# One encoder layer on eight cores: HGRN's level products in blocks of 32 tokens, the sample's products with operands swapped

## The edit

The products of HGRN's levels are cut into diagonal blocks of 32 tokens: 16 of 32 x 32 for the four heads at level 0 and where m is 16 or less, 8 of 32 x 32 at m = 32, 4 of 64 x 64 at m = 64; the sample's 64 x 64 product becomes two of 32 x 32. The sample's HGRN output and its cross-attention values are computed with operands swapped: the 16 token columns (a window of 32) become the loaded side, the 128 features the moving side, each head's result lies on its own 32 partitions, and one copy by ScalarE, one transpose on TensorE and further copies bring it back. The sample's end-state product moves from the middle of the cross attention to just ahead of MO, which now waits for all four copies of the values at once and no longer for the end states. GpSimd adds the squared blocks 1 and 2 of x to block 0, VectorE sums 4 to 7 into block 3 and adds the two sums. The last output is stored in parts of 1, 3 and 4 rows, where it was 2, 3 and 3. Two pairs of semaphores are also merged (left out here).

```diff
@@ -130,7 +130,7 @@
-LAST_ROWS = (slice(0, 2), slice(2, 5), slice(5, 8))
+LAST_ROWS = (slice(0, 1), slice(1, 4), slice(4, 8))
 LAST_PART = {"MV": 1, "V": MT, "I": MT, "K": 2, "F": 2}
@@ -369,7 +369,7 @@
-            return SQ[:, 1 + (kb - 1) % 3 if kb else 0, :]
+            return SQ[:, (0, 1, 2, 3, 1, 2, 1, 2)[kb], :]
@@ -519,6 +519,13 @@
+        def sample_window(h):
...
+            return min(h, HEADS - 2) * NQ
...
+        def sample_rows(h):
+            return 32 * h + h * NQ - sample_window(h)
@@ -563,6 +570,13 @@
+            def xsq(kb):
+                if kb in (1, 2):
+                    pool.wait_ge(S["x_sq"], kb + 1)
+                    if kb == 2:
+                        pool.wait_ge(S["x_early"], 1)
+                    pool.tensor_tensor(SQ[:, 0, :], SQ[:, 0, :], sqx(kb), ALU.add).then_inc(S["x_early"], 1)
@@ -803,7 +817,7 @@
                 pe.wait_ge(S["landed_small"], 16)
-                pe.wait_ge(S["x_acc"], KB - 1)
+                pe.wait_ge(S["x_acc"], KB - 3)
                 for g, (t0, t1) in enumerate(FEATS):
@@ -925,12 +940,22 @@
                 k, q = (KL, QL) if n else (KO, QO)
+                m = LEVELS[n - 1] if n else 1
                 for h in range(HEADS):
-                    cols = slice(h * OWN, (h + 1) * OWN)
-                    last = pe.matmul(PS[:, 2 + n % 2, cols], k[:, cols], q[:, cols], start=True, stop=True)
-                if n == 0 or LEVELS[n - 1] < NQ:
-                    last = pe.matmul(PS[0:HEADS * NQ, 4 + n % 2, 0:HEADS * NQ], k[:, OWP:OW], q[:, OWP:OW],
-                                     start=True, stop=True)
+                    if m == 64:
+                        keys, at = slice(h * OWN, h * OWN + m), slice(h * OWN + m, (h + 1) * OWN)
+                        last = pe.matmul(PS[0:m, 2 + n % 2, at], k[:, keys], q[:, at], start=True, stop=True)
+                        continue
+                    for b in range(0, 4, 2 if m == 32 else 1):
+                        t = h * OWN + 32 * b
+                        at = t + 32 if m == 32 else t
+                        last = pe.matmul(PS[32 * b:32 * b + 32, 2 + n % 2, at:at + 32], k[:, t:t + 32], q[:, at:at + 32],
+                                         start=True, stop=True)
+                if n == 0 or m < NQ:
+                    for b in range(HEADS * NQ // 32):
+                        at = slice(32 * b, 32 * b + 32)
+                        t = slice(OWP + 32 * b, OWP + 32 * b + 32)
+                        last = pe.matmul(PS[at, 4 + n % 2, at], k[:, t], q[:, t], start=True, stop=True)
                 last.then_inc(S["hg_lev"], 1)
@@ -963,26 +988,32 @@
                 pe.wait_ge(S["landed_state"], 16)
-                hg_out_sample(0)
+                for h in range(HEADS):
+                    at = sample_window(h)
+                    pe.matmul(PS[32 * h:32 * h + 32, 6, 0:P], AS[0:HEADS * NQ, at:at + 32], IM[0:HEADS * NQ, h, :],
+                              start=True, stop=False)
+                for h in range(HEADS):
+                    at = OWP + sample_window(h)
+                    last = pe.matmul(PS[32 * h:32 * h + 32, 6, 0:P], QO[:, at:at + 32], S0[:, h, :],
+                                     start=False, stop=True)
+                last.then_inc(S["hg_o"], 1)
             def hg_out_rest():
-                hg_out_sample(2).then_inc(S["hg_o"], 1)
...
-            def hg_out_sample(first):
-                for h in range(first, first + 2):
-                    q, qs = own_cols(QO, h)
-                    cols = slice(h * NQ, (h + 1) * NQ)
-                    pe.matmul(PS[:, 6, cols], IM[0:HEADS * NQ, h, :], AS[0:HEADS * NQ, cols], start=True, stop=False)
-                    last = pe.matmul(PS[:, 6, cols], S0[:, h, :], qs, start=False, stop=True)
-                return last
...
+                pe.wait_ge(S["hg_oc"], 1)
+                pe.transpose(PS[:, 6, P:2 * P], DD[:, 0:P], ident).then_inc(S["hg_o"], 1)
...
                     cols = slice(h * P, (h + 1) * P)
-                    pe.matmul(PS[:, 7, cols], KdT[:, h, :], I[:, MT - 1, cols], start=True, stop=True)
-                pe.matmul(PS[:, 1, :], KdS, IM[0:HEADS * NQ, :, :].rearrange("p h c -> p (h c)"),
+                    last = pe.matmul(PS[:, 7, cols], KdT[:, h, :], I[:, MT - 1, cols], start=True, stop=True)
+                last.then_inc(S["hg_kd2"], 1)
...
+            def hg_end_sample():
...
+                pe.matmul(PS[:, 0, :], KdS, IM[0:HEADS * NQ, :, :].rearrange("p h c -> p (h c)"),
                           start=True, stop=True).then_inc(S["hg_kd2"], 1)
@@ -1059,11 +1090,17 @@
                 pe.wait_ge(S["cr_pT"], b + 1)
-                for h in range(2 * b, 2 * b + 2) if b < 2 else range(HEADS):
+                if b == 2:
                     for t in range(2):
-                        w = cpT[:, h, t * P:(t + 1) * P] if b < 2 else cpT[:, HEADS, t * P + 32 * h:t * P + 32 * h + NQ]
-                        out = PS[:, 4 - b, h * P:(h + 1) * P] if b < 2 else PS[:, 2, h * NQ:(h + 1) * NQ]
-                        last = pe.matmul(out, (mv if b < 2 else cmv)[:, t, h * P:(h + 1) * P], w, start=t == 0, stop=t == 1)
+                        for h in range(HEADS):
+                            last = pe.matmul(PS[32 * h:32 * h + 32, 2, 0:P], cpT[:, HEADS, t * P + 32 * h:t * P + 32 * h + 32],
+                                             cmv[:, t, h * P:(h + 1) * P], start=t == 0, stop=t == 1)
+                    last.then_inc(S["cr_av"], 1)
+                    return
+                for h in range(2 * b, 2 * b + 2):
+                    for t in range(2):
+                        last = pe.matmul(PS[:, 4 - b, h * P:(h + 1) * P], mv[:, t, h * P:(h + 1) * P],
+                                         cpT[:, h, t * P:(t + 1) * P], start=t == 0, stop=t == 1)
                 last.then_inc(S["cr_av"], 1)
@@ -1091,21 +1128,17 @@
             cross_values(1)
+            pe.wait_ge(S["cr_o"], 2)
+            pe.transpose(PS[:, 6, 0:P], cp[:, 0, 0:P], ident).then_inc(S["cr_av"], 1)
+            hg_end_sample()
...
                 if c == 0:
-                    pe.wait_ge(S["cr_o"], 2)
-                    pe.wait_ge(S["hg_send"], 2)
+                    pe.wait_ge(S["cr_o"], 4)
                 if c >= 3:
...
                 out, first = PS[:, 1 + c % 3, 0:O], c % 2 * HEADS
-                if c == 0:
-                    own_product(out, UNIT["MO", 0], range(2), om, 0, HEADS)
-                    pe.wait_ge(S["cr_o"], 3)
-                    last = own_product(out, UNIT["MO", 0], range(2, HEADS), om, 2, HEADS)
-                else:
-                    last = own_product(out, UNIT["MO", c // 2], range(first, first + HEADS), om)
-                last.then_inc(S["mo_done"], 1)
+                own_product(out, UNIT["MO", c // 2], range(first, first + HEADS), om).then_inc(S["mo_done"], 1)
             for j in range(FFB):
@@ -1144,8 +1177,10 @@
             def xsq(kb):
-                if kb >= 4:
-                    act.wait_ge(S["x_acc"], kb - 3)
+                if kb in (4, 5):
+                    act.wait_ge(S["x_early"], kb - 3)
+                elif kb > 5:
+                    act.wait_ge(S["x_acc"], kb - 5)
                 act_(sqx(kb), xs[:, kb, :], ACT.Square, "x_sq")
@@ -1316,9 +1351,16 @@
                 act.wait_ge(S["hg_kdc"], 1)
+                act_(DD[:, 0:P], PS[:, 6, 0:P], ACT.Copy, "hg_oc")
...
+            def hg_out_rest():
+                act.wait_ge(S["hg_o"], 2)
                 act_(DD[:, 0:OWP], PS[:, 7, :], ACT.Copy, "hg_oc")
-                act_(DD[:, OWP:OW], PS[:, 6, 0:OW - OWP], ACT.Copy, "hg_oc")
-                act.wait_ge(S["hg_oc"], 2)
+                n = HEADS - 1
+                act_(blocks(DD[:, OWP:OWP + n * NQ], n), blocks(PS[:, 6, P:P + n * 32], n)[:, :, 0:NQ], ACT.Copy, "hg_oc")
+                at = P + sample_rows(n)
+                act_(DD[:, OWP + n * NQ:OW], PS[:, 6, at:at + NQ], ACT.Copy, "hg_oc")
+                act.wait_ge(S["hg_oc"], 4)
                 act_(KO[:], DD[:], ACT.Square, "hg_os")
@@ -1378,7 +1420,9 @@
                 if b == 1:
-                    act_(om[:, :, OWN:O], blocks(PS[:, 2, 0:HEADS * NQ], HEADS), ACT.Copy, "cr_o")
+                    act_(cp[:, 0, 0:P], PS[:, 2, 0:P], ACT.Copy, "cr_o")
+                elif b == 3:
+                    act_(om[:, :, OWN:O], blocks(PS[:, 6, 0:P], HEADS)[:, :, 0:NQ], ACT.Copy, "cr_o")
                 else:
@@ -1420,11 +1464,16 @@
             def xsq(kb):
-                if kb:
-                    dve.wait_ge(S["x_sq"], kb + 1)
-                    if kb > 1:
-                        dve.wait_ge(S["x_acc"], kb - 1)
-                    dve.tensor_tensor(SQ[:, 0, :], SQ[:, 0, :], sqx(kb), ALU.add).then_inc(S["x_acc"], 1)
+                if kb < 4:
+                    return
+                dve.wait_ge(S["x_sq"], kb + 1)
+                if kb > 4:
+                    dve.wait_ge(S["x_acc"], kb - 4)
```

(35 more changed lines are left out.)

## What the kernel has to compute

```python
h = rmsnorm(x, norm_mix)
q_sb, k_sb, v_sb, q_hg, f_hg, i_hg, g_hg = split(h @ w_in)            # each 512 wide
o_sb = rmsnorm(stick_breaking(q_sb, k_sb, v_sb), sb_gain)             # 8 heads of 64
log_f = logaddexp(log(lb), log1p(-lb) + log_sigmoid(f_hg))            # 4 heads of 128
k_hg  = (1 - lb) * sigmoid(-f_hg)
# HGRN, per head: cum = cumsum(log_f)
scores[t, s] = sum_k q[t, k] * k[s, k] * exp(cum[t, k] - cum[s, k])   # s <= t
o_hg  = scores @ i_hg + (q * exp(cum)) @ state
state = exp(last)[:, None] * state + (k * exp(last - cum)).T @ i_hg
x = x + concat(o_sb, rmsnorm(o_hg, hg_gain) * silu(g_hg)) @ w_out
p = softmax((rmsnorm(x) @ w_mq) @ mem_k.T * 128 ** -0.5)              # 4 heads, 256 memory tokens
x = x + (p @ mem_v) @ w_mo
x = x + square(relu(rmsnorm(x) @ w_ffn1)) @ w_ffn2
y = rmsnorm(x, norm_final)
```

## The kernel as it stood

| | us |
|---|---|
| time, median of 3 runs | 482.51 |
| the profiled execution's own time | 483.34 |
| its span on the slowest core (core 5) | 481.5 |
| spans of the eight cores | 476.7 to 481.5 |
| TensorE matmul busy | 468.3 (97%) |
| weight loads busy (they overlap the matmuls) | 432.6 (90%) |
| VectorE busy | 188.2 (39%) |
| ScalarE busy | 181.5 (38%) |
| GpSimd busy | 67.8 (14%) |
| DMA | 73.20 MB, mean 152 GB/s |

### One profiled run, no edit

How to read it: one execution, slowest core, us unless ns; L and a number is a source line. 1 busy time by engine, 2 the same in 40 slices (tenths; PEclk the granted TensorE clock), 3 DMA queues, 4 the chain that set the end, 5 groups by cost and what they waited for, 6 DMA issues and landing times.

```text
span 481.5 us, 7779 instructions; the slowest of 8 cores (476.7 to 481.5 us)
## 1 busy us (share of the span) xinstructions
PE 468.3 (97%) x3287; PEld 432.6 (90%) x3287; DVE 188.2 (39%) x300; ACT 181.5 (38%) x336; POOL 67.8 (14%) x98
## 2 busy tenths in 40 slices
PE   5999999999999999999999999999999999999995
PEld 5998888698988999978887989998999999999994
DVE  0885110085867975374575463115301111000001
ACT  2984111275686857543433345333411111001011
POOL 0002100021112221300121221220311111100000
PEclk9799999999999999999999999999999999999998
DMA  7944231013212202161001349999998888888001
GB/s 170 309 165 131 108 133 44 5 57 95 69 44 88 52 36 89 49 215 44 18 27 45 96 133 263 311 339 299 335 325 272 269 272 272 260 275 277 35 1 49
DMA packets 21523, 73.20 MB, mean 152 GB/s; under 512 B 2528, under 2 KB 3872, under 8 KB 21488
## 3 DMA queue, kind: packets, MB, share of 16 engines
q1 hardware_dynamic: 19504, 65.98, 42.7%
q0 software_dynamic: 1984, 6.72, 4.6%
HBM read 69.90 MB, written 2.75 MB: 151 GB/s over the span
## 4 chain that ended last, share of the span: by engine, by line
PE 92%; DVE 3%; DMA 2%; ACT 2%; issue 1%; SPq 0%; DVEq 0%; ACTq 0%
PE PS L699 37%; PE PS L686 7%; PE PS L687 7%; PE PS L688 7%; PE PS L736 6%; PE PS L737 6%; PE PS L738 6%; DMA sbuf_xs<-xT 2%; PE PS L876 2%; PE PS L843 2%; PE PS L731 2%; PE PS L861 2%; PE PS L930 1%; PE PS L942 1%; PE PS L1066 1%; ACT sbuf_lf L1134 1%
## 5 line engine op out<-in xcount | busy, mean ns | idle before, releaser
L699 PE MATMUL PS<-sbuf_hc,sbuf_raw 128*128 128x144 f32 x572 | 71.0, 286 | 0.1
L699 PEld LDWEIGHTS PS<-sbuf_hc,sbuf_raw 128*128 128x128 f32 x572 | 70.5, 190 | 0.3 <-ACT sbuf_hc L1134 0.3
L686 PE MATMUL PS<-sbuf_H,sbuf_w_hi 128*128 128x352 f32 (+1 forms) x192 | 64.4, 336 | 4.5 <-DVE sbuf_H L1413 4.5
L699 PE MATMUL PS<-sbuf_u,sbuf_raw 128*128 128x144 f32 x512 | 63.0, 286 | 0.0
L699 PEld LDWEIGHTS PS<-sbuf_u,sbuf_raw 128*128 128x128 f32 x512 | 62.9, 190 | 0.0
L687 PE MATMUL PS<-sbuf_H,sbuf_w_hi 128*128 128x352 f32 (+1 forms) x192 | 62.8, 327 | 0.0
L688 PE MATMUL PS<-sbuf_H,sbuf_w_lo 128*128 128x352 f32 (+1 forms) x192 | 62.6, 326 | 0.0
L686 PEld LDWEIGHTS PS<-sbuf_H,sbuf_w_hi 128*128 128x128 f32 x192 | 37.0, 193 | 8.2 <-issue 7.0
L688 PEld LDWEIGHTS PS<-sbuf_H,sbuf_w_lo 128*128 128x128 f32 x192 | 37.1, 193 | 0.0
L687 PEld LDWEIGHTS PS<-sbuf_H,sbuf_w_hi 128*128 128x128 f32 x192 | 37.1, 193 | 0.0
L1134 ACT ACTIVATE sbuf_sqc<-sbuf_h_own 128x144 f32<-128x144 f32 x24 | 7.7, 323 | 73.3 <-DVE sbuf_h_own L1648 58.5
(11 more groups left out here) (263 smaller groups left out, 818.2 us busy)
## 6 DMA issues: line engine op xcount, KB each, us to landing
sbuf_raw<-w SPq DMA_DIRECT2D x114, 512.0 KB, 5.6
sbuf_xs<-xT SPq DMA_DIRECT2D x8, 520.0 KB, 11.2
sbuf_xm<-memT POOLq DMA_DIRECT2D x1, 1024.0 KB, 8.9
sbuf_raw<-w SPq DMA_DIRECT2D x2, 320.0 KB, 9.5
sbuf_h_own<-xT POOLq DMA_DIRECT2D x1, 576.0 KB, 5.5
sbuf_sk<-sk POOLq DMA_DIRECT2D x1, 512.0 KB, 6.1
sbuf_sv<-sv POOLq DMA_DIRECT2D x1, 512.0 KB, 6.6
sbuf_otok<-lvl POOLq DMA_DIRECT2D x1, 512.0 KB, 7.2
```

Of the source, the lines that this page charges most:

```text
L686: pe.matmul(out, w[0], x[0], start=first, stop=False)
L699: last = pe.matmul(out, raw[raw_of(u)][:, b * P:(b + 1) * P], x[:, first + n, :], start=first + n == 0, stop=first + n == (of or len(block ...
```

## A guess before measuring

TensorE was taken to bound the kernel wherever the change acts. Gains of 2.2, 1.0 and 2.0 us, less 0.3 for MK's wait and the rest about zero, made 4.9 us less: 478.0 us predicted, range 475.0 to 482.5.

## Timing with the edit

The kernel now needs 1.1% less time.

The changed kernel took 476.84 us (median of 6 runs, 475.53 the lowest) against 482.0 us before (481.39 the lowest). The ratio is 0.9886, 95% interval 0.9859 to 0.9913: 1.1% or 5.5 us faster, inside 2%. The predicted 478.0 us and the forecast 4.9 us lie close to it. The profiled execution took 476.14 us, its slowest core 474.4 us; the median of the eight cores' spans is 478.8 us before and 473.6 us after.

What follows compares the result with a forecast made beforehand.

Steps and rivals of the forecast that it cites:

- TensorE bounds the kernel there, so what its stream loses is gained: Wherever the change acts, matmuls fill 97% of the span and TensorE waits for nobody at the levels; its stream's losses count.
- A record of 32 x 32 columns costs about 28 ns, so the prompt's levels lose 2.2 us: Eight prompt levels: 64 records at 132 ns (8.5 us) become 208 of 32 columns (5.8) and 8 of 64 (0.5).
- Nothing is charged for the step from full products to narrow ones: At the levels, the forecast sum priced records only and held no term for switching from full to narrow products.
- The sample's level products lose 1.0 us: Sample's HGRN levels: 10 records at 162 ns, 1.3 us with level 0 apart, become 20 narrow ones, 1.0 us less.
- The sample's HGRN output loses 2.0 us: Sample's HGRN output: 3.2 us becomes 16 narrow records with 128 moving columns, about 1.0, and a transpose, 0.2.
- The cross attention nets zero: Sample's cross values drop from 1.9 to about 1.0 us; the moved end-state product's 1.1 us hole, copy and transpose offset it.
- 0.3 us of the last level is lost in a longer wait for MK's weights: After the last level, 0.3 us of its gain goes into a longer wait before MK, paced by its weight split.
- Squares, stores and semaphores bring nothing: Squares at the start, stores and merged semaphores lie off TensorE's path: zero gain.
- The way to slower, a floor of about 60 ns for a narrow record: At that floor, 208 level records take 12.5 us, levels lose about 4 us, time nears 485 us; no separate chance given.

## Looking back

### Why the prediction was right in its outcome, and which terms were mis-sized

The time was forecast as 478.0 us and within 2%; it is 476.84 us, ratio 0.9886 (0.9859 to 0.9913), 5.5 us faster where the sum of the terms said 4.9. (From the 482.5 us known then the sum gives 477.6, not 478.0.) The main cause of the gain is the HGRN level products: cut into blocks of 32 columns, and issued so that neighbours lie in different groups of 32 array columns, a level of four heads takes 0.46 us where four full 128 x 128 products took 1.05 (the group is set by the partition at which the output starts). With that one part alone added to the kernel before, the time went to the ratio 0.9925 (0.9899 to 0.9951), 3.6 us less, and the stretch that holds all levels went from 70.3 to 66.0 us, just as with the whole change.

That the sum came so near is partly luck. The terms of the levels were wrong in both directions, one cost was left out, and the stretches of TensorE's stream got 5.9 us shorter (4.3 levels, 1.8 HGRN output, 0.2 lost in the cross attention), of which a last stretch that came out 0.5 us longer hid a part.

- *TensorE bounds the kernel there, so what its stream loses is gained.* Right. Its matmul busy time is 97% of the span before and after. With the level products alone its stream was 4.3 us shorter where the levels stand, and the kernel 3.6 us faster (2.4 to 4.9 by the interval).
- *A record of 32 x 32 columns costs about 28 ns, so the prompt's levels lose 2.2 us.* Mis-sized; this is the term that failed. It costs 15 ns, and those products fell from 8.5 to 3.9 us of busy time. The price had been taken from a row in which the loads of four products of 32 columns (two records each) were busy 25 ns each, as if that were the price of a short load. Those four products too lay in four different groups, so the row already held an overlap and could not give the price without one; and they moved 256 columns each, not 32. With all blocks in one group of array columns a record took 37 ns and the levels' stretch was 70.6 us; with the blocks in the same places but four in a row in one group, 28 ns and 68.4 us; with 32 columns loaded in the changed kernel's order but 128 moving, 34 ns and 70.2 us. (The last record's passage is in these figures; from start to start they are 32, 23 and 26 ns, and 8.5 ns in the changed kernel.) So the gain needs both: few moving columns, and neighbours in different column groups. Cut blocks that all lay in one group gained nothing.
- *Nothing is charged for the step from full products to narrow ones.* No reason was given, and it costs 0.09 to 0.10 us at each of the eight levels: the first narrow product starts that much later behind the full product ahead of it than a full one had, in all 0.76 us on core 4. It is the same with all blocks in one group, with 128 moving columns and with the level products alone, and absent where 128 columns were loaded. So the 5.0 us that the level products themselves gave back became 4.2.
- *The sample's level products lose 1.0 us.* Mis-sized the other way: their busy time fell from 1.6 to 1.3 us. There are only two blocks of 32, and the busy time of so short a row is mostly the length of its last record: 1.0/16 = 63 ns a record. With the prompt's products, 3.2 us were forecast for all levels and 4.3 measured.
- *The sample's HGRN output loses 2.0 us.* Nearly right: its products fell from 3.2 to 0.8 us and a transpose (0.3), and the stretch from the state to the output projection from 36.9 to 35.1 us, 1.8 less. It was not tried alone; with the level products alone the stretch stayed at 36.9.
- *The cross attention nets zero.* Nearly: 0.2 us longer. The swapped products fell from 1.9 to 0.6 us, but the moved end-state product left a wait of 0.9 us and stood in front of MO. With that product put back to its old place and everything else changed, the stretch from the output projection to MO was 17.8 us instead of 18.3, against 18.1 before the change.
- *0.3 us of the last level is lost in a longer wait for MK's weights.* Wrong: that wait is 1.2 us before and after. The likely reason, read from the two traces and not tried, is that VectorE cuts the low part of that weight at a time that follows from TensorE's own earlier products, so it moved up with them (272.64 us where it was 276.62 on core 4).
- *Squares, stores and semaphores bring nothing.* Right as far as the traces tell: 11.2 us to the first split product and 185.8 us on from there, both before and after. The 0.5 us by which the last stretch was longer is not put down to the store: with the same store it was absent in four of five other kernels.
- *The way to slower, a floor of about 60 ns for a narrow record.* It did not come; the dearest record with 32 loaded columns in any run, among the prompt's levels, was 37 ns. But at 37 ns the levels gained nothing: their stretch was 70.6 us against 70.3 before.

The page "TensorE: Matmul & The Clock Gate" of the Trainium skill, Part 3 ("Packing small matmuls"), states that products whose outputs start at different multiples of 32 partitions land in different column groups and run concurrently. This case agrees: 14 ns a record in the changed kernel's level against 37 ns with all in one group. The same page's section "LDWEIGHTS (loading the stationary operand)" gives the time of a load by its columns alone, as the number of columns divided by 1.2; by that our estimate is 27 ns for 32 and 107 for 128. The nearest spacings here, from start to start, are 32 ns for 32 columns in one group and 112 ns for 128, 5 ns above both figures.

### What to carry to other kernels

Before a product is cut into narrow ones, look up on TensorE which group of 32 array columns (the output's first partition) each falls into: one level of 16 blocks took 0.46 us with the group changing at every product, 0.90 us with four in a row in one group and 1.20 us all in one, and four full products took 1.05 us. Put the loop over column groups innermost and cut the moving side too: with 128 columns moving the level took 1.08 us. Count about 0.1 us for each step from full products to narrow ones, here 0.76 us over eight levels. Where an operand of 16 columns moves through 128 loaded ones, price a swap of the two with its copy and transpose: it was worth 1.8 us in the HGRN output, and 0.3 us in the cross attention as long as the end-state product stayed in its place. A price read from a row of narrow records holds only for their own pattern of groups and their own moving columns; read record by record, starts in fours 6 to 7 ns apart tell such an overlap, and the four products of 32 columns in the kernel before already had them. And a product that fills a wait should not be moved without saying what fills that wait next: here the move cost 0.5 us.

### What the runs showed of the hardware beyond what was expected

- The loads of different column groups overlap although all of them use all 128 rows: 176 loads of 32 columns were busy 2.1 us over four groups and 6.0 us in one, while one load lasted 112 and 113 ns. The products start in fours, 6 to 7 ns apart; in one group they start 32 ns apart.
- A step from products of 128 loaded columns to products of 32 or 64 takes 0.09 to 0.10 us ahead of the first narrow one: 202 ns where it was 109, 216 where it was 122, 327 where it was 230. It is there for all the narrow forms tried and absent where 128 columns stayed loaded.
- Full loads with few moving columns (114 ns a record, six levels of them) came with a lower granted clock: 0.91 and then 0.75 as means of two stretches of 20 us on core 4, where matmuls were busy all the time; in them the clock fell to the lower of its two levels, 1.2 GHz, for some microseconds at a time and came back to 2.4. On the same core the changed kernel's levels had 1.00, and so had one of the eight cores (core 7) in this run too. The mean clock of the eight cores was 0.966 to 0.993 in that run and 0.992 to 0.998 in the changed kernel. What in the activity brings it down was not separated.
